# Experts' gate and up weights in blocks of 1024 columns instead of 512

## What was changed

Gate and up are now worked in three blocks of 1024 columns and a last one of 512. In a wide block a unit holds two k tiles of 1024 columns, so that the rows of its load are 4 KB long; four units of gate fill banks 0 and 1 together, then four of up fill banks 2 and 3. The silus and the products come in pairs behind the block, and the paired transposes of a block follow the first unit of the next one. `combine` now stands between gate and up of the first block, still behind four units. In the first round the small VectorE work that looks for overflowing experts (`overflow_ranks`, `overflow_round`) moves with the blocks.

```diff
--- before.py
+++ after.py
@@ -58,6 +58,7 @@
 D_UNITS = EFF // 256
 E_UNITS = 4 * GU_STEPS + D_UNITS
 EK = EFF // P
+BLOCKS = [(0, 2), (2, 2), (4, 2), (6, 1)]
 OVER = 3
 COLS = EXPERTS + OVER + 1
 
@@ -201,19 +202,18 @@
 
 
     p = Plan()
-    for j in range(GU_STEPS):
-        b = 2 * (j % 2)
-        p.unit(("g", j, 0), n=1, banks=[b])
-        p.unit(("g", j, 1), n=0)
-        p.unit(("u", j, 0), n=1, banks=[b + 1])
-        p.unit(("u", j, 1), n=0)
-        if j == 0 and not first:
-            for i in range(4):
-                p.step(("combine", i), banks=[4 + i])
-        if j:
-            p.step(("hT", j - 1), banks=[4 + j % 2])
-        if j == 1:
-            p.step("selT", banks=[6])
+    for j, wide in BLOCKS:
+        for name, b in (("g", 0), ("u", 2)):
+            for q in range(2 * wide):
+                p.unit((name, j, q), n=0 if q else wide, banks=[b, b + 1])
+                if name == "g" and q == 0 and j:
+                    for i in (j - 2, j - 1):
+                        p.step(("hT", i), banks=[4 + (i + 1) % 2])
+                    if j == 2:
+                        p.step("selT", banks=[6])
+            if name == "g" and j == 0 and not first:
+                for i in range(4):
+                    p.step(("combine", i), banks=[4 + i])
     for n in range(D_UNITS):
         p.unit(("d", n), n=0)
         if n == 0:
@@ -576,10 +576,11 @@
                         src = t["w_e_d"][0, bass.ds(e, 1), 256 * n:256 * n + 256, :]
                         k = 2
                     else:
-                        name, j, half = key
+                        name, j, q = key
+                        wide = dict(BLOCKS)[j]
                         c0 = 512 * j + (EFF if name == "u" else 0)
-                        src = t["w_e_gu"][0, bass.ds(e, 1), 512 * half:512 * half + 512, c0:c0 + 512]
-                        k = 4
+                        k = 4 // wide
+                        src = t["w_e_gu"][0, bass.ds(e, 1), P * k * q:P * k * q + P * k, c0:c0 + 512 * wide]
                     sp.dma_start(place.rearrange("p (k n) -> p k n", k=k),
                                  src.rearrange("o (k p) n -> p (o k) n", p=P)).then_inc(raw_loaded[slot], 16)
 
@@ -941,21 +942,22 @@
                     act.wait_ge(unit_done, rounds(prev, E_UNITS, E_UNITS, U0))
                     for i in range(2):
                         act.activation(ye_hi[:, 512 * i:512 * i + 512], bank[6 + i][:, :], ACT.Copy).then_inc(y_hi_ready, 1)
-                for j in range(GU_STEPS):
-                    n = plan.unit_no[("g", j, 1)]
+                for j, wide in BLOCKS:
+                    if j:
+                        round_to(plan.before[("hT", j - 1)] + 2)
+                        for i in (j - 2, j - 1):
+                            wait_step(("hT", i))
+                            act.activation(eT_hi[:, 4 * i:4 * i + 4, :], bank[4 + (i + 1) % 2][:, :], ACT.Copy)\
+                               .then_inc(hT_hi_ready, 1)
+                    if j == 2:
+                        wait_step("selT")
+                        act.activation(selT[:, :, :], bank[6][:, 0:T], ACT.Copy).then_inc(drained[6], 1)
+                    n = plan.unit_no[("g", j, 2 * wide - 1)]
                     round_to(n + 1 + 2)
                     act.wait_ge(unit_done, rounds(prev, E_UNITS, E_UNITS, U0 + n + 1))
-                    b = 2 * (j % 2)
-                    act.wait_ge(h_ready, rounds(prev, GU_STEPS, GU_STEPS, HF + j - 1))
-                    act.activation(esilu[:, j % 2, :], bank[b][:, :], ACT.Silu).then_inc(drained[b], 1)
-                    if j == 0:
-                        continue
-                    round_to(plan.before[("hT", j - 1)] + 2)
-                    wait_step(("hT", j - 1))
-                    act.activation(eT_hi[:, 4 * j - 4:4 * j, :], bank[4 + j % 2][:, :], ACT.Copy).then_inc(hT_hi_ready, 1)
-                    if j == 1:
-                        wait_step("selT")
-                        act.activation(selT[:, :, :], bank[6][:, 0:T], ACT.Copy).then_inc(drained[6], 1)
+                    for h in range(wide):
+                        act.wait_ge(h_ready, rounds(prev, GU_STEPS, GU_STEPS, HF + j + h - 1))
+                        act.activation(esilu[:, h, :], bank[h][:, :], ACT.Silu).then_inc(drained[h], 1)
                 round_to(plan.before[("hT", GU_STEPS - 1)] + 2)
                 wait_step(("hT", GU_STEPS - 1))
                 act.activation(eT_hi[:, EK - 4:EK, :], bank[5][:, :], ACT.Copy).then_inc(hT_hi_ready, 1)
@@ -1458,9 +1460,9 @@
                     rest_units(prev, done_to[0], min(n, E_UNITS))
                     done_to[0] = max(done_to[0], n)
 
-                def wait_drained(key):
-
-                    b, n = plan.bank[key][0]
+                def wait_drained(key, i=0):
+
+                    b, n = plan.bank[key][i]
                     dve.wait_ge(drained[b], rounds(prev, first.used[b], rnd.used[b], route.used[b] + n + 1))
 
                 def wait_step(key):
@@ -1480,26 +1482,31 @@
                         dve.tensor_tensor(ye_lo[:, 512 * i:512 * i + 512], bank[6 + i][:, :],
                                           ye_hi[:, 512 * i:512 * i + 512].bitcast(F32), ALU.subtract)\
                            .then_inc(drained[6 + i], 1)
-                for j in range(GU_STEPS):
-                    rest_to(plan.unit_no[("u", j, 1)] + 1 + 2)
-                    dve.wait_ge(unit_done, rounds(prev, E_UNITS, E_UNITS, U0 + plan.unit_no[("u", j, 1)] + 1))
-                    wait_drained(("g", j, 0))
-                    b, n = plan.bank[("u", j, 0)][0]
-                    dve.tensor_tensor(eh[:, j % 2, :], bank[b][:, :], esilu[:, j % 2, :], ALU.mult).then_inc(drained[b], 1)
-                    wait_drained(("u", j, 0))
-                    dve.sem_inc(h_ready, 1)
+                for j, wide in BLOCKS:
                     if j:
+                        rest_to(plan.before[("hT", j - 1)] + 2)
+                        hidden_rest(j - 2)
                         hidden_rest(j - 1)
                     elif prev is not None:
+                        rest_to(plan.before[("combine", 3)] + 2)
                         for i in range(4):
                             wait_step(("combine", i))
                             dst = acc[:, i // 2, 512 * (i % 2):512 * (i % 2) + 512]
                             dve.scalar_tensor_tensor(out=dst, in0=bank[4 + i][:, :], scalar=wtab[:, i // 2, bass.ds(prev, 1)],
                                                      in1=dst, op0=ALU.mult, op1=ALU.add).then_inc(drained[4 + i], 1)
+                    n = plan.unit_no[("u", j, 2 * wide - 1)]
+                    rest_to(n + 1 + 2)
+                    dve.wait_ge(unit_done, rounds(prev, E_UNITS, E_UNITS, U0 + n + 1))
+                    for h in range(wide):
+                        wait_drained(("g", j, 0), h)
+                        dve.tensor_tensor(eh[:, h, :], bank[2 + h][:, :], esilu[:, h, :], ALU.mult)\
+                           .then_inc(drained[2 + h], 1)
+                        wait_drained(("u", j, 0), h)
+                        dve.sem_inc(h_ready, 1)
                     if prev is None and j == 2:
                         overflow_ranks()
-                    if prev is None and j > 2 and j - 3 < OVER:
-                        overflow_round(j - 3)
+                    if prev is None and j >= 2:
+                        overflow_round(j // 2 - 1)
                 rest_to(plan.before[("hT", GU_STEPS - 1)] + 2)
                 hidden_rest(GU_STEPS - 1)
                 if prev is None:
@@ -1910,21 +1917,23 @@
                     i = plan.unit_no[key]
                     pe.wait_ge(lo_ready, rounds(prev, E_UNITS, E_UNITS, U0 + i + 1))
                     s = (U0 + i) % SPLIT
-                    kt = 2 if key[0] == "d" else 4
+                    kt = 2 if key[0] == "d" else 4 // dict(BLOCKS)[key[1]]
                     return (w[:, s, :].rearrange("p (k n) -> p k n", k=kt) for w in (w_hi, w_lo))
 
-                def columns(name, j):
-
-                    b, n = plan.bank[(name, j, 0)][0]
-                    for half in range(2):
-                        hi, lo = unit((name, j, half))
-                        if half == 0:
+                def rows(name, j, wide, q):
+
+                    hi, lo = unit((name, j, q))
+                    kt = 4 // wide
+                    for h in range(wide):
+                        b, n = plan.bank[(name, j, 0)][h]
+                        if q == 0:
                             drained_to(b, n)
-                        for k in range(4):
-                            kk = 4 * half + k
-                            last = product3(bank[b][:, :], xe_hi[:, kk, :], xe_lo[:, kk, :], hi[:, k, :], lo[:, k, :],
+                        cols = slice(512 * h, 512 * h + 512)
+                        for k in range(kt):
+                            kk = kt * q + k
```

(30 more changed lines are left out.)

## What the kernel has to compute

```python
    def expert_block(args):
        xe, e = args
        g, u = jnp.split(xe @ w_gu[e], 2, axis=-1)      # w_gu[e]: 1024 x 7168
        return (jax.nn.silu(g) * u) @ w_d[e]            # w_d[e]: 3584 x 1024
```

## Baseline

| what | value |
|---|---|
| median of 3 runs | 1997.38 us (1996.12 to 1997.67) |
| span of the profiled execution | 1995.9 us |
| TensorE busy | 1914.0 us, 96% |
| VectorE busy, ScalarE busy | 1484.8 us (74%), 1130.7 us (57%) |
| 1300 to 1500 us: TensorE, VectorE, ScalarE busy | 199.56, 174.92, 142.25 us |
| the same stretch: granted clock, DMA share, GB/s | 1.00, 0.96, 353 |
| one split of a unit, ScalarE and VectorE | 1917 and 2296 ns |
| starts of successive matmuls at 1303 us | 1303.11, 1303.34, 1303.56, 1303.79 us |
| rows of the experts' loads | 2 KB for gate and up, 4 KB for down |

### One profiled run, no edit

The page is one execution under the profiler, slowest core; times in us unless marked ns, Lnnn a source line. Parts: engine busy times, 40 slices in busy tenths (PEclk is TensorE's granted clock), DMA queues, the critical chain, the costliest instruction groups (busy, mean ns, idle before and its releaser), DMA issues.

```text
span 1995.9 us, 29370 instructions
## 1 busy us (share of the span) xinstructions
PE 1914.0 (96%) x11642; PEld 1712.8 (86%) x11642; DVE 1484.8 (74%) x1204; ACT 1130.7 (57%) x906; POOL 99.9 (5%) x70
## 2 busy tenths in 40 slices
PE   8999999899989999998799999999999999999996
PEld 7999999899879999987678888888888888888885
DVE  4785674655556855664798988889888899888896
ACT  4543444333336444443476776767767677676773
POOL 3000020200022000011200000000000000000001
PEclk9999999899999999999699999999999999999998
DMA  9655544355555475542499999999999999999992
GB/s 263 197 179 185 192 151 145 135 183 185 190 164 169 133 214 182 190 148 85 151 345 334 351 372 350 356 348 352 368 351 353 351 351 373 341 355 355 357 366 102
DMA packets 297578, 512.56 MB, mean 257 GB/s; under 512 B 25096, under 2 KB 142264, under 8 KB 297488
## 3 DMA queue, kind: packets, MB, share of 16 engines
q1 hardware_dynamic: 293888, 501.25, 72.7%
q0 software_dynamic: 3200, 9.83, 1.6%
q10 hardware_dynamic: 400, 0.20, 0.0%
HBM read 509.80 MB, written 1.44 MB: 256 GB/s over the span
## 4 chain that ended last, share of the span: by engine, by line
PE 86%; DVE 8%; issue 3%; ACT 2%; DMA 0%; PEld 0%; DVEq 0%; PEldq 0%; SPq 0%; ACTq 0%
PE bank L1565 27%; PE bank L1567 26%; PE bank L1566 26%; DVE w_lo L1362 2%; PE bank L1881 2%; ACT w_hi L915 1%; DVE xT_hi L1016 1%; PE bank L1934 1%; DVE acc L1497 1%; PE bank L1779 1%; PE bank L1800 1%; ACT w_hi L728 0%; PE bank L1625 0%; DMA x<-x 0%; DVE eh L1488 0%
## 5 line engine op out<-in xcount | busy, mean ns | idle before, releaser
L1362 DVE TENSOR_TENSOR w_lo<-raw,w_hi 128x2048 fp32r<-128x2048 f32 x288 | 654.1, 2296 | 83.5 <-ACT w_hi L915 81.8
L915 ACT ACTIVATE w_hi<-raw 128x2048 fp32r<-128x2048 f32 x288 | 550.6, 1917 | 98.7 <-PE bank L1567 98.6
L1000 DVE TENSOR_TENSOR w_lo<-raw,w_hi 128x2048 fp32r<-128x2048 f32 (+1 forms) x141 | 326.4, 2317 | 317.0 <-ACT w_hi L728 316.2
L728 ACT ACTIVATE w_hi<-raw 128x2048 fp32r<-128x2048 f32 (+1 forms) x141 | 268.2, 1904 | 470.5 <-PE bank L1567 453.2
L1565 PE MATMUL bank<-xT_hi,w_hi 128*128 128x256 f32 x1200 | 347.4, 289 | 18.7 <-DVE xT_lo L1017 18.5
L1565 PE MATMUL bank<-w_hi,xe_hi 128*128 128x512 f32 x896 | 355.8, 397 | 5.5 <-DVE w_lo L1362 4.6
L1567 PE MATMUL bank<-w_hi,xe_lo 128*128 128x512 f32 x896 | 350.1, 391 | 0.0
L1566 PE MATMUL bank<-w_lo,xe_hi 128*128 128x512 f32 x896 | 349.7, 390 | 0.0
L1566 PE MATMUL bank<-xT_lo,w_hi 128*128 128x256 f32 x1200 | 343.4, 286 | 0.0
L1567 PE MATMUL bank<-xT_hi,w_lo 128*128 128x256 f32 x1200 | 343.2, 286 | 0.0
L1565 PEld LDWEIGHTS bank<-xT_hi,w_hi 128*128 128x128 f32 x1200 | 234.1, 195 | 23.4 <-issue 15.9
(11 more groups left out here) (326 smaller groups left out, 2701.6 us busy)
## 6 DMA issues: line engine op xcount, KB each, us to landing
raw<-w_e_gu SPq DMA_DIRECT2D x192, 1024.0 KB, 7.4
raw<-w_e_d SPq DMA_DIRECT2D x96, 1024.0 KB, 7.4
raw<-w_in SPq DMA_DIRECT2D x50, 1024.0 KB, 5.3
raw_more<-w_e_gu SPq DMA_DIRECT2D x32, 1024.0 KB, 7.4
raw<-w_ff_gu SPq DMA_DIRECT2D x22, 1024.0 KB, 5.1
raw<-w_xkv SPq DMA_DIRECT2D x16, 1024.0 KB, 5.4
raw_more<-w_e_d SPq DMA_DIRECT2D x16, 1024.0 KB, 7.3
raw<-w_ff_d SPq DMA_DIRECT2D x11, 1024.0 KB, 4.8
```

Of the source, the lines that this page charges most:

```text
L728: act.activation(w_hi[:, u % SPLIT, 0:f], raw[:, u % RAW, 0:f], ACT.Copy).then_inc(hi_ready, 1)
L915: act.activation(w_hi[:, u % SPLIT, :], place, ACT.Copy).then_inc(hi_ready, 1)
L1000: dve.tensor_tensor(w_lo[:, u % SPLIT, 0:f], raw[:, u % RAW, 0:f], w_hi[:, u % SPLIT, 0:f].bitcast(F32), ALU.subtract).then_inc(lo_ready, 1)
L1362: dve.tensor_tensor(w_lo[:, u % SPLIT, :], expert_raw(i)[1], w_hi[:, u % SPLIT, :].bitcast(F32), ALU.subtract).then_inc(lo_ready, 1)
```

## Forecast, written ahead of the run

TensorE was taken to set the pace in the experts' stage, so only waits around small VectorE work could move: -5 + 2.5 + 2 = -0.5 us, giving about 1997 us, range 1991 to 2006 us.

## Timing with the edit

Change in run time: +0.4%.

The changed kernel takes 2005.3 us (median of 5 runs, 2003.92 to 2008.53), the kernel before 1997.67 us beside it (5 runs): a ratio of 1.004 with a 95% interval of 1.0029 to 1.0052. It is slower by 0.4%, about 7.6 us.

The account below looks back on a forecast made before the run.

Parts of the forecast that it names:

- the 4 KB rows are worth nothing: Weight loads in the experts' stage: longer rows speed up something that nobody waits for, worth zero.
- the wait behind the accumulations goes: Later rounds: product moved behind the up block, saving most of roughly 1.2 us of wait per round, about -5 us.
- the pairs cost 0.1 us per block border, 2.5 us in all: Three block borders in 8 rounds: paired products and remainders leave splits next to no margin, 0.1 us each, +2.5 us.
- the first round grows by 2 us: First round: overflow ranks and first overflow round fall together behind two products; the 5.6 us wait grows about 2 us.
- The strongest way to the other side: Paired drains make TensorE wait 0.5 us at each of 24 block borders, 12 us, about 2006 us; slower by over 0.2%: 0.27.

## Review

### Why the prediction was wrong

The forecast was 1997 us, no change that matters; the kernel takes 2005.3 us instead of 1997.67 (ratio 1.004, interval 1.0029 to 1.0052). It is slower.

**The main cause.** Pairing the small work put it where the other engines need its result or its engine at once. A round is the work of one expert; each of the seven later rounds took 124.11 us before and 124.76 us after. In it TensorE now waits three times about 0.25 us, in the middle of the paired transposes, for the second of the two products that VectorE makes in a row, and twice 0.21 us for a split (a unit's rounding on ScalarE and remainder on VectorE) that is late because ScalarE did two silus ahead of its rounding: 1.17 us in all, against 0.49 us that the change saved. Each was taken away by itself, and both bear it out. With only the paired transposes taken apart a round took 124.48 us, with only the silus moved behind one more rounding 124.25 us, and with both edits 123.60 us; the kernel with both took 1994.9 us, 0.16% less than the kernel before the change (interval 0.07 to 0.26%). Neither edit touches the blocks of 1024 columns, the loads or the banks.

**That the 4 KB rows are worth nothing: right.** The argument was that no engine waited for a load. With each unit of a wide block fetched by two loads with rows of 2 KB, and all else as in the change, the kernel took 2004.62 us, 0.32% more than the kernel before, and a round 124.76 us, the same as with 4 KB. The Trainium skill (Perfetto Trace Analysis, section DMA Optimizations) says that going from 2 KB to 4 KB or 8 KB can raise throughput a good deal, and calls it the main remedy for a program that is bound by its DMAs. This kernel's DMA share of 0.96 looks like such a program; but ScalarE's idle time ahead of its rounding ended with a matmul, never with a landing, so it is not one: the remedy does not apply in this trace, and the round did not move.

**That the wait behind the accumulations goes: right, but too large.** The forecast was that moving the product away from in front of the four accumulations saves most of 1.2 us of waits for splits per round, 5 us in all. The wait at that place was 0.49 us by the distances of the matmuls' starts, so the gain is 7 x 0.49 = 3.4 us. Three things had made it large. The 8.4 us of waits that it started from were the weight loads' 6.7 us plus the matmuls' 1.7 us, which count the same waits twice. The row's 6.7 us have a second place, 0.29 us at the third unit of a round, which the change left as it was. And 0.64 us of idle on the weight loads, which run ahead of the matmuls, was only 0.49 us of time lost.

**That the pairs cost 0.1 us per block border, 2.5 us in all: the step that failed.** They cost 1.17 us in a later round, where 0.3 had been allowed, and 8.2 us in seven. The forecast looked at the wrong place. It feared for the unit behind the transposes, which came in time, and took the products only as load on VectorE. The product is also what the transposes read: before the change one whole step of four units lay between them, after it a single unit of 2.73 us, in which VectorE first finishes a split and then makes two products of 0.68 us with 0.22 us between them. These gaps could be seen before the change, as 0.33 and 0.23 us of idle time behind single products, but the forecast counted 1.4 us for the two. And it left ScalarE out: it is idle for over a quarter of its time (142.79 us busy in 200), but works in order, so two silus ahead of a rounding still make the third unit behind a gate block late (the rounding about 1 us, TensorE 0.21 us).

**That the first round grows by 2 us: the size right by luck, the reason wrong.** It grew from 116.49 to 118.53 us. The reason given was that the ranking of overflowing experts and the first overflow round now stand together. With the ranking moved one block earlier the round still took 118.55 us. By the distances of starts 1.14 us of the growth are the groups of transposes (2.56 to 3.70 us, with the same waits for the second product as elsewhere); the remaining 0.9 us are more and longer waits for splits. In the kernel with both edits the round was 117.46 us, still 1.0 us above that of before. What that last microsecond is due to stays open; that VectorE has no time to spare in this round and any small work delays a split wherever it stands would fit, but is only argued.

**The strongest way to the other side** was put at 0.5 us of wait at each of 24 block borders, from the paired drains of the transposes, and 2006 us. It came near the time: the measured 1.17 us per round is 0.39 us for each of the three borders. Its mechanism was another, though: TensorE waits for the second product and for splits behind the silus, and the units behind the paired transposes came in time. The forecast gave a kernel slower by over 0.2% a chance of only 0.27.

### What to carry to other kernels

When small work is moved or bunched on engines that work in order, check for each piece two times: when its reader needs it (count the reader's other work in between, here one unit of 2.73 us), and what stands behind it on its own engine; average load (ScalarE 57%, VectorE 74%) answers neither. Let an engine do the work that the bottleneck needs soon before the work whose input has not yet come: here one rounding ahead of the silus cost nothing and was worth 0.5 us per round. Removing one of two late inputs may gain little until the other goes too, since the wait moves to the next place: 0.28 and 0.51 us alone were 1.16 us together.

### What was not expected of the hardware

Two products of 0.68 us that read different banks and write different halves start 0.91 us apart, not 0.68: the program signals after each that it is finished, and VectorE stands idle 0.22 us for it. Where nothing has to be waited for between them, two successive drains of 512 columns, which are subtractions with another output type, took 1.28 us together:

```profile
1038.06 1.28 DVE L1475 TENSOR_TENSOR eT_lo<-bank,eT_hi 128x512 fp32r<-128x512 f32 x2
```

And a busy share of TensorE of 199.87 us out of 200 went with a slower round than 199.56 us did: with overlapping records of matmuls, waits of 0.1 to 0.3 us appear only in the distance of their starts.
